# Bias rows read from a scratch tensor in HBM instead of from on-chip memory, with the queries in reverse order

## The chip, the cores and the metric

The kernel runs on all 8 cores of one Trainium2 chip. Each core handles 128 of the 1024 query tokens, reads the 512 tokens before them as well, and needs nothing from the other cores. A core has TensorE (matmuls), VectorE, ScalarE and GpSimd for element-wise work, and SyncE, which here issues every DMA. The metric is the device time in microseconds (us) of the slowest core. The kernel before takes 660.18 us, the median of three runs (657.54 to 660.28).

## The reference, cut to what matters

One block over x (1024 x 2048): RMS norm, one projection to all branches, two attentions, gates, two branch projections, an output projection, and a second norm. What the change touches is the bias of the two attentions:

```python
# A: 16 heads, chunks of 64 tokens, each attends to itself + 8 previous chunks
rel = n_prev * CHUNK + i - kk                   # query position minus key position
idx = np.clip(rel, -128, 128) + 128
sc = einsum(q, k) + rel_table[:, idx]           # (head, query, key)
sc = where(valid, sc, -1e30); p = softmax(sc)

# B: 16 query heads, 2 key/value heads, itself + 1 previous chunk, with a sink per head
bias = t5_table[t5_bucket(-rel)]                # again a function of rel alone
...
```

The bias of a head depends only on the distance between query and key. So the 128 x 256 block of biases next to the diagonal is one row of 383 numbers, shifted by one for each query. For mixer A the keys farther away all have the same clipped distance, and that constant is taken out of the row.

## The kernel before, in words

All products are done in float32 accuracy with three matmuls each: the operand is split into a rounded part (hi) and the rest (lo), and hi x hi, hi x lo and lo x hi are added. Weights come in pieces of 128 x 1024 floats (512 KB), 228 of them. For each piece SyncE loads it to one of 5 slots of `raw` (L575), ScalarE writes `w_hi` (L541), VectorE writes `w_lo` (L545), and TensorE uses both. A slot of `raw` is free once `w_lo` of its piece is written, so SyncE waits for `lo_ready` ahead of each load.

The program is written out by hand in the same order for every engine (`stage_table`). First the own tokens' first group (8 pieces) and the shared keys and values of mixer B (4 pieces). Then 16 steps; step i has a key or value tile of two pieces in four parts each (L705, positions k0 to k7; about 7 us of TensorE for a piece), and then a group of the own tokens' projection of eight pieces (L658 to L660, positions o0 to o7; about 1.4 us for a piece). Attention work for a pair of heads m is put between: `b_scores`, `a_scores` for the pair's heads 0 and 1, turns (transposes), `values`. Behind the 16 steps follow the branch projections (32 pieces) and the output projection (32 pieces).

The bias goes this way. At stage `bias_rows` (step 0, k3) TensorE makes the 16 x 384 rows of both mixers from the tables (L833, L835), and VectorE copies them to `ext_sb` (L1224), a row of a head in one partition. SyncE waits for that copy and issues the loads of the far mask (L602). Then it issues the first `load_bias_b` and `load_bias_a` (L584). Each is two DMAs, one for each head of the pair. Each of these writes 128 partitions x 256 floats, and partition p gets the window of 256 floats that starts at P - 1 - p of the head's row. GpSimd adds the near mask (L1324, L1328), and VectorE adds the bias to the scores and finds the maximum (L1187, L1174). As soon as that has been done for pair m (`max_ready`), SyncE issues the windows of pair m + 1 into the same tile: after `b_scores` for `bias_b`, after the second `a_scores` for `bias_a`. SyncE works in order, and its DMAs share one queue on each of 16 DMA engines, so window loads stand between loads of weights both on SyncE and in the queue.

The other places that the change touches: the q groups are turned to `T` in PSUM (L759), ScalarE copies them out as `head_hi` and `head_lo`, rounded (L977), and VectorE writes the differences (L1095, called from L1138). After the values, VectorE multiplies the result `O` in PSUM by the gate to `z_t` (L1212), ScalarE rounds it to `head_hi` (L1024) and VectorE writes `head_lo` (L1218).

Of the kernel before, what the change touches and what calls it, by code (L numbers as in the profile page):

```python
# [299 lines left out]
def masks(core):  # L300

    q = np.arange(P)[:, None] + core * P
    k = np.arange(CTX)[None, :] + (core + 1) * P - CTX
    out = []
    for prev in (A_PREV, B_PREV):
        qc, kc = q // CHUNK, k // CHUNK
        out.append(np.where((k >= 0) & (kc <= qc) & (kc >= qc - prev), 0.0, NEG).astype(np.float32))
    return out[A][:, :FAR], np.stack([out[A][:, FAR:], out[B][:, FAR:]], 1)


def build(nc, x_t, x_own, gain, final_gain, weights, table_a, table_b, sinks, sel_a, sel_b, far_mask, near_mask,
          ident_in, out):

    with ExitStack() as ctx:
# [154 lines left out]
        ext_made = sem("ext_made")  # L469
        ext_copied = sem("ext_copied")  # L470
        bias_a_loaded = sem("bias_a_loaded")
        bias_b_loaded = sem("bias_b_loaded")
# [83 lines left out]
        def _(sp):  # L556
# [22 lines left out]
            def load_bias(near, mixer, m, loaded):  # L579

                for a in range(2):
                    row = ext_sb[EXT_ROW[mixer] + 2 * m + a:EXT_ROW[mixer] + 2 * m + a + 1, :]
                    windows = bass.AP(row.tensor, row.offset + P - 1, [row.ap[0], [-1, P], [1, NEAR]])
                    sp.dma_start(near[:, a], windows).then_inc(loaded, 16)  # L584
# [7 lines left out]
            def tick(g, stages):  # L592
                first = g + LEAD + RAW + (LATE_RAW if g >= AT_BRANCH else 0)
                extra = LATE_RAW if g == AT_BRANCH - 1 else 0
                for n in range(first, min(first + extra + 1, PIECES)):
                    load_w(n)
                for s in stages:
                    if s[0] == "bias_rows":

                        sp.wait_ge(ext_copied, 2)  # L600
                        for a in range(2):
                            sp.dma_start(bias_a[:, a, :FAR], far_mask).then_inc(masks_ready, 16)  # L602
                        load_bias_b(0)
                        load_bias_a(0)
                    if s[0] == "a_scores" and s[2] == 1 and s[1] < PAIRS - 1:
                        sp.wait_ge(max_ready, a_use(s[1], 1) + 1)
                        load_bias_a(s[1] + 1)
                    if s[0] == "b_scores" and s[1] < PAIRS - 1:
                        sp.wait_ge(max_ready, b_use(s[1]) + 1)
                        load_bias_b(s[1] + 1)  # L610
# [307 lines left out]
        def _(act):  # L918
# [26 lines left out]
            def run(s):  # L945
# [27 lines left out]
                elif name == "own_turn":  # L973
                    kind, mixer, r = GROUPS[s[1]]
                    if kind == "q":
                        for a, rows in enumerate(pair_rows):
                            last = nc.scalar.activation(q_cross[a][rows, mixer, four_pairs(r)], T_FOUR[rows], ACT.Copy)  # L977
                        last.then_inc(turn_hi_ready, 1)
# [105 lines left out]
        def _(dve):  # L1084
# [26 lines left out]
            def run(s):  # L1111
# [22 lines left out]
                elif name == "own_turn":  # L1134
                    kind, mixer, r = GROUPS[s[1]]
                    if kind == "q":
                        pairs = four_pairs(r)
                        turn_lo(s, [(q_cross[a][pair_rows[1 - a], mixer, pairs], T_FOUR[rows], q_cross[a][rows, mixer, pairs])  # L1138
                                    for a, rows in enumerate(pair_rows)])
# [67 lines left out]
                elif name == "values":  # L1207
# [3 lines left out]
                    for a, rows in enumerate(pair_rows):  # L1211
                        last = nc.vector.tensor_tensor(z_t[rows, mixer, m], O[rows, a * P:(a + 1) * P], z_t[rows, mixer, m],  # L1212
                                                       ALU.mult)
                    last.then_inc(gated, 1)
# [202 lines left out]
```

## Time and profile before

| | |
|---|---|
| median of three runs | 660.18 us (657.54 to 660.28) |
| profiled execution, span of the slowest core (3) | 651.9 us |
| its own time around the span | the page gives none apart from the span |
| TensorE busy, VectorE busy | 592.8 us (91%), 451.3 us (69%) |
| ScalarE, GpSimd busy | 382.5 us (59%), 117.6 us (18%) |
| HBM read, mean rate | 128.08 MB, 198 GB/s |
| q1 (all DMAs of SyncE) | 133.34 MB, 79.6% of 16 engines' span |

The cores, with their spans and the longest time for which TensorE waited for `w_lo` ahead of L658:

| core | 0 | 1 | 2 | 3 | 4 | 5 | 6 | 7 |
|---|---|---|---|---|---|---|---|---|
| span, us | 650.7 | 651.1 | 651.6 | 651.9 | 650.2 | 644.9 | 650.4 | 647.6 |
| longest wait, us | 11.2 | 11.3 | 11.3 | 12.4 | 11.3 | 11.1 | 12.0 | 11.2 |

A span goes from the first to the last instruction of a core. "Busy" leaves out waiting; the busy time of the matmuls is modelled, as they are pipelined. The granted clock is given as a share of TensorE's full speed, so 1.00 is 2.4 GHz and 0.50 is 1.2 GHz. The DMA share is the part of the time for which the 16 DMA engines had a packet in work, whatever its rate.

### The profile page before, as it was taken

What the parts mean: (1) busy time and instruction counts of PE and PEld (TensorE: products, weight loads), DVE (VectorE), ACT (ScalarE), POOL (GpSimd) and SP (SyncE); (2) the same over time, 40 slices, a digit from 0 to 9 for tenths busy, and PEclk for the clock granted to TensorE, in tenths of its full rate; (3) what the DMA queues carried; (4) which work ended last, traced back from release to release, by engine and by line L of the source; (5) the groups of instructions that cost most, each with busy time, mean ns of one, the idle gap of its engine ahead of it and who ended that gap; (6) DMA issues with size and microseconds to landing.
All of it is one profiled execution on the core that took longest, in us unless ns stands there. A gap on an engine that the chain in (4) does not pass through costs nothing.

```text
span 651.9 us, 8524 instructions; the slowest of 8 cores (644.9 to 651.9 us)
## 1 busy us (share of the span) xinstructions
PE 592.8 (91%) x3300; PEld 521.1 (80%) x3300; DVE 451.3 (69%) x534; ACT 382.5 (59%) x476; POOL 117.6 (18%) x82
## 2 busy tenths in 40 slices
PE   3689929897999999999999999999999999988993
PEld 3478829796989898979899898989889898766882
DVE  4998734756475848575666757475756668999994
ACT  5647425645554655475656456574855576666783
POOL 4756700100010101011010101010110101255010
PEclk9889959998999999999999999999999999999998
DMA  8996797749486888696878777896978779999982
GB/s 260 302 292 195 47 217 129 211 150 178 161 188 157 189 152 242 104 267 108 258 117 229 164 206 175 213 260 105 276 126 235 143 224 336 301 320 309 314 291 64
DMA packets 41464, 133.88 MB, mean 205 GB/s; under 512 B 5040, under 2 KB 9552, under 8 KB 41296
## 3 DMA queue, kind: packets, MB, share of 16 engines
q1 hardware_dynamic: 41424, 133.34, 79.6%
q8 instruction: 26, 0.43, 0.3%
q14 instruction: 14, 0.11, 0.1%
HBM read 128.08 MB, written 1.05 MB: 198 GB/s over the span
## 4 chain that ended last, share of the span: by engine, by line
PE 57%; DVE 22%; DMA 7%; ACT 6%; POOL 3%; issue 3%; SPq 0%; ACTq 0%; DVEq 0%
PE ps L705 33%; DVE w_lo L545 15%; PE ps L658 6%; DMA raw<-weights_in 6%; PE ps L660 5%; PE ps L659 5%; ACT w_hi L541 4%; PE ps L745 4%; DVE x_lo L1088 2%; DMA x_land<-x_t_in 2%; DVE head_lo L1218 1%; POOL u_scaled L1338 1%; POOL mixed L1340 1%; PE ps L799 1%; DVE z_t L1212 1%
## 5 line engine op out<-in xcount | busy, mean ns | idle before, releaser
L545 DVE TENSOR_TENSOR w_lo<-raw,w_hi 128x1024 fp32r<-128x1024 f32 x198 | 255.1, 1319 | 60.0 <-ACT w_hi L541 57.1
L541 ACT ACTIVATE w_hi<-raw 128x1024 fp32r<-128x1024 f32 x198 | 204.7, 1056 | 84.0 <-DMA raw<-weights_in 71.8
L658 PE MATMUL ps<-w_hi,x_hi 128*128 128x512 f32 x256 | 105.2, 411 | 33.0 <-DVE w_lo L545 32.7
L705 PE MATMUL ps<-x_hi,w_hi 128*128 128x320 f32 x512 | 119.5, 315 | 4.4 <-DVE w_lo L545 4.4
L705 PE MATMUL ps<-x_lo,w_hi 128*128 128x320 f32 x512 | 117.7, 311 | 0.0
L705 PE MATMUL ps<-x_hi,w_lo 128*128 128x320 f32 x512 | 117.7, 311 | 0.0
L659 PE MATMUL ps<-w_lo,x_hi 128*128 128x512 f32 x256 | 101.9, 398 | 0.0
L660 PE MATMUL ps<-w_hi,x_lo 128*128 128x512 f32 x256 | 101.7, 397 | 0.0
L705 PEld LDWEIGHTS ps<-x_hi,w_hi 128*128 128x128 f32 x512 | 86.7, 191 | 6.3 <-DVE w_lo L545 5.1
L658 PEld LDWEIGHTS ps<-w_hi,x_hi 128*128 128x128 f32 x256 | 49.2, 192 | 49.3 <-DVE w_lo L545 23.9
L705 PEld LDWEIGHTS ps<-x_lo,w_hi 128*128 128x128 f32 x512 | 86.9, 191 | 0.0
L705 PEld LDWEIGHTS ps<-x_hi,w_lo 128*128 128x128 f32 x512 | 86.6, 190 | 0.0
L1328 POOL TENSOR_TENSOR bias_a<-bias_a,near_sb 128x256 f32<-128x256 f32 x16 | 20.5, 1304 | 229.6 <-DMA bias_a<-ext_sb 229.6
L660 PEld LDWEIGHTS ps<-w_hi,x_lo 128*128 128x128 f32 x256 | 49.2, 192 | 11.0
L659 PEld LDWEIGHTS ps<-w_lo,x_hi 128*128 128x128 f32 x256 | 49.4, 193 | 8.8
L1324 POOL TENSOR_TENSOR bias_b<-bias_b,near_sb 128x256 f32<-128x256 f32 x16 | 18.8, 1193 | 175.3 <-DMA bias_b<-ext_sb 175.3
L1095 DVE TENSOR_TENSOR p_lo<-ps,p_hi 128x640 fp32r<-128x640 f32 (+1 forms) x24 | 18.7, 780 | 42.4 <-ACT p_hi L1016 28.3
L545 DVE TENSOR_TENSOR w_lo<-raw_late,w_hi 128x1024 fp32r<-128x1024 f32 x30 | 43.6, 1488 | 0.8 <-ACT w_hi L541 0.3
L1024 ACT ACTIVATE head_hi<-z_t 128x128 fp32r<-128x128 f32 x16 | 5.0, 312 | 52.2 <-DVE z_t L1212 52.2
L541 ACT ACTIVATE w_hi<-raw_late 128x1024 fp32r<-128x1024 f32 x30 | 31.2, 1059 | 4.3 <-PE ps L660 4.2
L1016 ACT ACTIVATE p_hi<-ps 128x640 fp32r<-128x640 f32 x16 | 11.3, 707 | 32.9 <-PE ps L799 32.9
L1002 ACT ACTIVATE probs<-probs,small 128x640 f32<-128x640 f32 x16 | 13.3, 833 | 24.2 <-DVE small L1174 24.2
(143 smaller groups left out, 820.9 us busy)
## 6 DMA issues: line engine op xcount, KB each, us to landing
raw<-weights_in SPq DMA_DIRECT2D x198, 512.0 KB, 6.3
raw_late<-weights_in SPq DMA_DIRECT2D x30, 512.0 KB, 7.3
x_land<-x_t_in SPq DMA_DIRECT2D x10, 512.0 KB, 7.1
bias_b<-ext_sb SPq DMA_DIRECT2D x16, 128.0 KB, 10.1
bias_a<-ext_sb SPq DMA_DIRECT2D x16, 128.0 KB, 10.9
residual<-x_own_in SPq DMA_DIRECT2D x1, 1024.0 KB, 14.4
out<-y SPq DMA_DIRECT2D x4, 256.0 KB, 4.3
z_t<-final_gain_in SPq DMA_DIRECT2D x2, 256.0 KB, 8.7
```

What stands on the lines that cost most here:

```text
L541: nc.scalar.activation(w_hi[:, g % SPLIT], raw_piece(g), ACT.Copy).then_inc(hi_ready, 1)
L545: nc.vector.tensor_tensor(w_lo[:, g % SPLIT], raw_piece(g), w_hi[:, g % SPLIT].bitcast(F32), ALU.subtract).then_inc(lo_ready, 1)
L658: nc.tensor.matmul(out_ap, s_hi, m_hi, start=first, stop=False)
L659: nc.tensor.matmul(out_ap, s_hi, m_lo, start=False, stop=False)
L660: return nc.tensor.matmul(out_ap, s_lo, m_hi, start=False, stop=last)
L705: mm = nc.tensor.matmul(ps[:, KV_BANK + h, :HALF_CTX], w[:, g % SPLIT, cols], x[:, kt, h * HALF_CTX:(h + 1) * HALF_CTX], start=(kt == 0 an ...
L745: mm = nc.tensor.matmul(ps[:, bank_of(h), :width], q, k[:, cols], start=(n == 0), stop=(n == 1))
L1002: nc.scalar.activation(probs[:, :], probs[:, :], ACT.Exp, bias=neg_max[:, 0:1], scale=-1.0, accum_out=exp_sum[:, 0:1]).then_inc(exp_ready, 1)
L1088: nc.vector.tensor_tensor(x_lo[:, kts, cols], gained[:, j % 2], x_hi[:, kts, cols].bitcast(F32), ALU.subtract).then_inc(x_ready, 1)
L1095: last = nc.vector.tensor_tensor(low, whole, high.bitcast(F32), ALU.subtract)
L1324: last = nc.gpsimd.tensor_tensor(bias_b[:, a], bias_b[:, a], near_sb[:, B], ALU.add)
L1328: last = nc.gpsimd.tensor_tensor(bias_a[:, a, FAR:], bias_a[:, a, FAR:], near_sb[:, A], ALU.add)
```

## The change

The rows made at stage `bias_rows` are stored to a tensor `ext_rows` in HBM (2 mixers x 16 heads x 384 floats), and SyncE waits for both stores ahead of the first windows. All 32 window DMAs (16 for each mixer) read from there. The source pattern now steps forward from partition to partition, so partition p holds query 127 - p. For this the masks are built in reverse order of queries, the q turns read PSUM backwards along the queries, and the product with the gate reads `O` backwards, which restores the order.

```diff
--- before.py
+++ after.py
@@ -305,10 +305,18 @@
     for prev in (A_PREV, B_PREV):
         qc, kc = q // CHUNK, k // CHUNK
         out.append(np.where((k >= 0) & (kc <= qc) & (kc >= qc - prev), 0.0, NEG).astype(np.float32))
+    out = [mask[::-1] for mask in out]
     return out[A][:, :FAR], np.stack([out[A][:, FAR:], out[B][:, FAR:]], 1)
 
 
-def build(nc, x_t, x_own, gain, final_gain, weights, table_a, table_b, sinks, sel_a, sel_b, far_mask, near_mask,
+def backwards(ap):
+
+
+    *dims, (step, count) = [list(d) for d in ap.ap]
+    return bass.AP(ap.tensor, ap.offset + step * (count - 1), [*dims, [-step, count]])
+
+
+def build(nc, ext_rows, x_t, x_own, gain, final_gain, weights, table_a, table_b, sinks, sel_a, sel_b, far_mask, near_mask,
           ident_in, out):
 
     with ExitStack() as ctx:
@@ -468,6 +476,7 @@
         turn_hi_ready = sem("turn_hi_ready")
         ext_made = sem("ext_made")
         ext_copied = sem("ext_copied")
+        ext_stored = [sem(f"ext_stored{mixer}") for mixer in range(2)]
         bias_a_loaded = sem("bias_a_loaded")
         bias_b_loaded = sem("bias_b_loaded")
         bias_a_ready = sem("bias_a_ready")
@@ -579,8 +588,8 @@
             def load_bias(near, mixer, m, loaded):
 
                 for a in range(2):
-                    row = ext_sb[EXT_ROW[mixer] + 2 * m + a:EXT_ROW[mixer] + 2 * m + a + 1, :]
-                    windows = bass.AP(row.tensor, row.offset + P - 1, [row.ap[0], [-1, P], [1, NEAR]])
+                    row = ext_rows[mixer, 2 * m + a]
+                    windows = bass.AP(row.tensor, row.offset, [[1, P], [1, NEAR]])
                     sp.dma_start(near[:, a], windows).then_inc(loaded, 16)
 
             def load_bias_a(m):
@@ -598,8 +607,13 @@
                     if s[0] == "bias_rows":
 
                         sp.wait_ge(ext_copied, 2)
+                        for mixer in range(2):
+                            sp.dma_start(ext_rows[mixer], ext_sb[EXT_ROW[mixer]:EXT_ROW[mixer] + HEADS, :])\
+                                .then_inc(ext_stored[mixer], 16)
                         for a in range(2):
                             sp.dma_start(bias_a[:, a, :FAR], far_mask).then_inc(masks_ready, 16)
+                        for mixer in range(2):
+                            sp.wait_ge(ext_stored[mixer], 16)
                         load_bias_b(0)
                         load_bias_a(0)
                     if s[0] == "a_scores" and s[2] == 1 and s[1] < PAIRS - 1:
@@ -974,7 +988,8 @@
                     kind, mixer, r = GROUPS[s[1]]
                     if kind == "q":
                         for a, rows in enumerate(pair_rows):
-                            last = nc.scalar.activation(q_cross[a][rows, mixer, four_pairs(r)], T_FOUR[rows], ACT.Copy)
+                            last = nc.scalar.activation(q_cross[a][rows, mixer, four_pairs(r)], backwards(T_FOUR[rows]),
+                                                        ACT.Copy)
                         last.then_inc(turn_hi_ready, 1)
                     else:
                         nc.scalar.activation(z_t[:, mixer, four_pairs(r)], T_FOUR, ACT.Copy).then_inc(turn_taken, 1)
@@ -1135,7 +1150,8 @@
                     kind, mixer, r = GROUPS[s[1]]
                     if kind == "q":
                         pairs = four_pairs(r)
-                        turn_lo(s, [(q_cross[a][pair_rows[1 - a], mixer, pairs], T_FOUR[rows], q_cross[a][rows, mixer, pairs])
+                        turn_lo(s, [(q_cross[a][pair_rows[1 - a], mixer, pairs], backwards(T_FOUR[rows]),
+                                     q_cross[a][rows, mixer, pairs])
                                     for a, rows in enumerate(pair_rows)])
                 elif name == "vb_turn":
                     turn_lo(s, [(vb_lo[:, h, :, u], T_VB[:, :, h], vb_hi[:, h, :, u])
@@ -1209,8 +1225,8 @@
                     dve.wait_ge(turn_taken, TURN["own_turn", gate_of(GROUPS, "z", mixer, m)] + 1)
                     dve.wait_ge(values_ready, value_use(mixer, m) + 1)
                     for a, rows in enumerate(pair_rows):
-                        last = nc.vector.tensor_tensor(z_t[rows, mixer, m], O[rows, a * P:(a + 1) * P], z_t[rows, mixer, m],
-                                                       ALU.mult)
+                        last = nc.vector.tensor_tensor(z_t[rows, mixer, m], backwards(O[rows, a * P:(a + 1) * P]),
+                                                       z_t[rows, mixer, m], ALU.mult)
                     last.then_inc(gated, 1)
                 elif name == "gated_lo":
                     _, mixer, m = s
@@ -1411,6 +1427,7 @@
     nc = bacc.Bacc("TRN2", target_bir_lowering=False, num_devices=CORES, dynamic_dma_scratch_size=512)
     args = [nc.dram_tensor(k, v.shape, F32, kind="ExternalInput").ap() for k, v in in_maps[0].items()]
     out = nc.dram_tensor("out", (P, D_MODEL), F32, kind="ExternalOutput").ap()
-    build(nc, *args, out)
+    ext_rows = nc.dram_tensor("ext_rows", (2, HEADS, EXT), F32, kind="Internal").ap()
+    build(nc, ext_rows, *args, out)
     r = run_bass_kernel_spmd(nc, in_maps, core_ids=list(range(CORES)))
     return np.concatenate([r.results[c]["out"] for c in range(CORES)])[None]
```

The change moves instructions on one engine only, SyncE. The first place is stage `bias_rows`. `ext_sb` is the row tile on the chip, `ext_rows` the tensor in HBM, `raw` a slot for weights. Before:

```order
L575 DMA raw<-weights_in 128x1024 [waits lo_ready]
L602 DMA bias_a<-far_mask_in 128x384 [waits ext_copied]
L602 DMA bias_a<-far_mask_in 128x384
L584 DMA bias_b<-ext_sb 128x1x256 x2
L584 DMA bias_a<-ext_sb 128x1x256 x2
L575 DMA raw<-weights_in 128x1024 [waits lo_ready] x10
```

and in the changed kernel:

```order
L584 DMA raw<-weights_in 128x1024 [waits lo_ready]
L611 DMA ext_rows<-ext_sb 16x384 [waits ext_copied]
L611 DMA ext_rows<-ext_sb 16x384
L614 DMA bias_a<-far_mask_in 128x384 x2
L593 DMA bias_b<-ext_rows 128x256 [waits ext_stored1,ext_stored0]
L593 DMA bias_b<-ext_rows 128x256
L593 DMA bias_a<-ext_rows 128x256 x2
L584 DMA raw<-weights_in 128x1024 [waits lo_ready] x10
```

Two stores have come in ahead of the masks, and the first window load now waits for both of them. The load of weights behind the windows stands where it stood.

The second place is the next refills, of `bias_b` and then of `bias_a`, on SyncE in steps 1 and 2. Before:

```order
L584 DMA bias_b<-ext_sb 128x1x256 [waits max_ready]
L584 DMA bias_b<-ext_sb 128x1x256
L575 DMA raw<-weights_in 128x1024 [waits lo_ready] x11
L584 DMA bias_a<-ext_sb 128x1x256 [waits max_ready]
L584 DMA bias_a<-ext_sb 128x1x256
L575 DMA raw<-weights_in 128x1024 [waits lo_ready] x10
```

and in the changed kernel:

```order
L593 DMA bias_b<-ext_rows 128x256 [waits max_ready]
L593 DMA bias_b<-ext_rows 128x256
L584 DMA raw<-weights_in 128x1024 [waits lo_ready] x11
L593 DMA bias_a<-ext_rows 128x256 [waits max_ready]
L593 DMA bias_a<-ext_rows 128x256
L584 DMA raw<-weights_in 128x1024 [waits lo_ready] x10
```

Nothing has moved here; the source is another. The later refills have the same form.

## Rows read from the trace of the kernel before

**Rows 1.** The page: busy per engine, GB/s in 40 slices, the chain by line.

```profile
PE 592.8 (91%) x3300; PEld 521.1 (80%) x3300; DVE 451.3 (69%) x534; ACT 382.5 (59%) x476; POOL 117.6 (18%) x82
...
GB/s 260 302 292 195 47 217 129 211 150 178 161 188 157 189 152 242 104 267 108 258 117 229 164 206 175 213 260 105 276 126 235 143 224 336 301 320 309 314 291 64
...
PE ps L705 33%; DVE w_lo L545 15%; PE ps L658 6%; DMA raw<-weights_in 6%; PE ps L660 5%; PE ps L659 5%; ACT w_hi L541 4%; PE ps L745 4%; DVE x_lo L1088 2%; DMA x_land<-x_t_in 2%; DVE head_lo L1218 1%; POOL u_scaled L1338 1%; POOL mixed L1340 1%; PE ps L799 1%; DVE z_t L1212 1%
```

**Rows 2.** TensorE's waits, 60:100, 100:163, 163:544: total us, times, longest us.

```profile
PE ps L658 <- DVE w_lo L545: 12.4, 1, 12.4
...
PE ps L705 <- DVE w_lo L545: 3.6, 1, 3.6
PE ps L759 <- ACT tok L968: 1.2, 1, 1.2
...
PE ps L658 <- DVE w_lo L545: 4.3, 6, 0.9
```

**Rows 3.** TensorE's last matmul (timeline), then the chain: start us, us, what.

```profile
80.58 0.39 PE L660 MATMUL ps<-w_hi,x_lo 128*128 128x512 f32 x1
...
75.63 15.39 DMA raw<-weights_in
...
93.42 0.79 PE ps L658
...
96.34 5.87 PE ps L705 x36
```

**Rows 4.** SyncE's timeline, 56:100: start us, us, instruction, times.

```profile
65.73 0.80 SPq L602 DMA_DIRECT2D bias_a<-far_mask_in  x2
66.57 1.24 SPq L584 DMA_DIRECT2D bias_b<-ext_sb  x2
67.86 7.73 SPq L584 DMA_DIRECT2D bias_a<-ext_sb  x2
75.63 24.32 SPq L575 DMA_DIRECT2D raw<-weights_in  x10
```

**Rows 5.** Stretches: us, five engines' busy time (times), PEclk, DMA share, GB/s.

```profile
67.00:68.00 1.00, 1.00 (x8) 1.00 (x8) 1.00 (x2) 0.50 (x3) 0.91 (x2) 1.00 0.94 323
...
76.00:80.00 4.00, 4.00 (x21) 3.37 (x21) 3.25 (x3) 0.60 (x2) 0.81 (x2) 1.00 0.78 25
...
88.00:92.00 4.00, 0.00 (x0) 0.00 (x0) 0.00 (x0) 0.95 (x1) 1.40 (x2) 0.50 1.01 394
```

**Rows 6.** The tile ext_sb: from issue to landing of its DMAs.

```profile
DMA to landing us min/median/max: 7.2/10.9/17.8
```

**Rows 7.** Landings of far mask and output; two stretches during final_gain's broadcast.

```profile
DMA to landing us min/median/max: 2.4/2.4/2.5
...
DMA to landing us min/median/max: 3.7/4.3/4.9
...
411.00:413.00 2.00, 2.00 (x14) 1.87 (x14) 1.69 (x7) 1.90 (x3) 0.00 (x0) 1.00 1.00 319
413.00:415.00 2.00, 2.00 (x15) 2.00 (x14) 0.83 (x4) 1.91 (x5) 0.00 (x0) 1.00 0.78 173
```

**Rows 8.** Second hole: chain, one stretch, weight landings of L575 in 140:165.

```profile
147.73 9.90 DMA raw<-weights_in
...
160.03 8.13 PE ps L705 x36
...
175.17 5.28 PE ps L705 x36
...
160.00:164.00 4.00, 3.97 (x15) 3.98 (x16) 3.23 (x3) 2.91 (x3) 0.00 (x0) 0.50 0.97 272
...
DMA to landing us min/median/max: 3.6/6.8/10.9
```

**Rows 9.** The chain, 163:544: its one transfer of weights.

```profile
281.33 5.67 DMA raw<-weights_in
```

**Rows 10.** Groups by form: VectorE's reads of PSUM, whole and in two pieces.

```profile
L1212 DVE TENSOR_TENSOR z_t<-ps,z_t 64x128 f32<-64x128 f32 x32 | 9.2, 288 | 26.4 <-PE ps L660 26.2
...
L1095 DVE TENSOR_TENSOR vb_lo<-ps,vb_hi 128x128 fp32r<-128x128 f32 x4 | 0.9, 276 | 0.0
```

## The prediction, made before the changed kernel ran

> **What bounds the kernel now.** I read the page first, then the waits by stretch, the chain of waits around the longest ones, SyncE's queue there, and the DMA rates beside it. The page [rows 1] shows TensorE busy for 592.8 of 651.9 us, so the time is TensorE's work plus what it idles. On the chain by line the transfers of weights (raw<-weights_in) hold 6%, nearly 40 us. Those matter here, since the change touches transfers. The waits by stretch [rows 2] say where TensorE idles: between 60 and 163 us once for 12.4, once for 3.6 and once for 1.2 us. From 163 us to the end of the loop over the heads (544 us) no wait is over 0.9 us. The table of the cores above has the same long wait on all eight, so the slowest core is no special case.
>
> **The first hole.** The chain [rows 3] goes from the weight DMA issued at 75.63 us, which needs 15.39 us to land, over w_hi and w_lo to the matmul at 93.42 us. TensorE's last matmul ahead of it starts at 80.58. SyncE's queue [rows 4] shows that the weight is late twice over. The loads of bias_b go out at 66.57, those of bias_a at 67.86, and the second pair takes 7.73 us to issue, so the next weight leaves only at 75.63. Then it queues behind the bias data. The DMA rate [rows 5] is 25 GB/s from 76 to 80 us while the DMA engines are 0.78 busy: they are occupied and hardly move anything. By the landings, 4 x 128 KB took from 66.6 to some 84 us, 30 GB/s. What is read is a window of one row, which lies in one partition of ext_sb. Such a load lands after 7.2 to 17.8 us, 10.9 in the middle [rows 6].
>
> **The change, part by part.**
>
> *Source of the 32 window loads.* Count, bytes and packet length (1 KB) stay; the source becomes HBM. The trace has no HBM read with 1 KB packets, so I bound its rate. The load of the far mask (1.5 KB packets) lands after 2.4 us [rows 7], and the stretch in which it moves, 67 to 68 us, shows 323 GB/s [rows 5]. The broadcast of final_gain reads the same 2 KB of HBM for all 128 partitions, as the windows nearly do; while it moves, the stretches show 173 to 319 GB/s [rows 7]. The bound from below is today's 25 GB/s, for which HBM would have to be as narrow as the one partition. I take 250 GB/s, the middle of the broadcast's: 512 KB in 2.1 us instead of 17, and a pair landed after some 3 us instead of 10.
>
> *Two stores and the wait behind them.* Two stores of 24 KB go out ahead of the masks, as the first two orders in the section on the change show, at 0.4 us each like the masks' (0.80 for two, [rows 4]); then SyncE waits for both. The trace has no small store. Bounds are the far mask's 2.4 us and the output stores' longest, 4.9 us [rows 7]. SyncE's course: 65.73 + 0.8 (stores, the second out at 66.1) + 0.8 (masks); stores landed at 68.5 to 71.0; four window loads at 0.62 us (1.24 for two, [rows 4]) to 71.0 to 73.5. Queued behind this wait on SyncE are the window loads and the weights, nothing else. The first weight leaves at 71.0 to 73.5 and lands at 74.6 to 80.1: 3.6 us is the shortest landing of a weight [rows 8], and up to 3.0 us are added if 512 KB go ahead of it at 173 GB/s. TensorE would want it at 80.81 (80.58 plus one matmul's step of 0.23), and 2.4 us pass between a landing (75.63 + 15.39 = 91.02) and its matmul at 93.42, so the deadline is 78.4. Near the middle, at 77, nothing is left of the hole; at the upper end 1.7 us are.
>
> *What the first hole is worth.* 12.5 us idle. Then the clock: from 88 to 92 us it stands at 0.50 [rows 5], the lower of the two levels, after TensorE had been idle. The six matmuls from 93.42 take until 96.34, 2.9 us against 6 x 0.23 = 1.4, and the next 36 take 5.87 us [rows 3] against 5.28 for such 36 later in the same answer [rows 8]. That is 1.5 + 0.6 = 2.1 us. Together 14.6 us.
>
> *The second hole.* A refill of bias_a goes out shortly before the weight of 147.73, which lands after 9.90 us. TensorE idles 3.6 us [rows 2], the clock is 0.50 from 160 to 164 us, and the 36 matmuls from 160.03 take 8.13 instead of 5.28 us [rows 8]: 3.6 + 2.85 = 6.5 us. With the windows from HBM the weight lands after 3.6 to 6.8 us, at 151.3 to 154.5. It is wanted by 154.0, because TensorE's wait began at 156.4 (160.03 less 3.6) and 2.4 us lie between landing and matmul. So all 6.5 us go, or all but 0.5 and its clock.
>
> *The third.* The wait of 1.2 us at L759 [rows 2] lies between the two holes, in a course that starts with empty slots. Whether it is their after-effect the trace does not say; I count half, 0.6 us.
>
> *The later refills.* The other pairs slow the queue in the same way, but are issued with key and value matmuls still to come. After 163 us the chain of the loop holds one weight transfer, 5.67 us at 281.33 [rows 9], and TensorE's waits there are six of at most 0.9 us [rows 2]. I count 0, with at most 3 us more.
>
> *Queries in reverse.* The q turns on ScalarE and VectorE (four each, in halves) and the 32 products z_t read PSUM backwards; counts and bytes stay. No row has a backward read. The nearest is vb_lo, which reads 128 elements a partition in two pieces of 64 at a stride: 0.276 us, no dearer than z_t's 0.288 for 128 in one piece [rows 10]. I take 0. A gain is excluded, since the work is the same; the other end is a doubling, of which the 16 pairs of z_t can lie on the chain, 16 x 0.58 = 9.3 us. The masks are reversed ahead of the launch: nothing.
>
> **Sum.** 14.6 + 6.5 + 0.6 = 21.7 us off the profiled execution's span of 651.9 us, so 630.2. The page gives no time around the span; the median of the runs, 660.18, is 8.3 us above it, and I keep that. 660.2 - 21.7 = **638.5 us**.
>
> **Rivals.**
> (a) Only the first hole goes. For: the second weight's bounds touch its deadline, and an idle TensorE drops to the low clock again. Against: most of the interval is before the deadline. 660.2 - 14.6 = 645.6.
> (b) The windows take HBM rate from the weights. For: these move at 394 GB/s right after the hole [rows 5]. 32 x 128 KB = 4.2 MB at that rate are 10.6 us, if every byte delayed the chain. Against: the loop's slices move some 100 to 280 GB/s [rows 1]. 638.5 + 10.6 = 649. The Trainium skill (HBM Reference, Specifications) gives each core about 358 GB/s when both cores of a pair stream; an estimate by that share is 11.7 us, so 650. The stretch of 394 GB/s is over that share, so the trace does not agree with it as a ceiling over 4 us.
> (c) More goes: later waits of ScalarE for weights pull the chain too. 638.5 - 3 = 635.5.
> (d) Slower. All 128 windows of a load start within 512 bytes of one HBM row. If HBM served them one behind another, no faster than the one partition, the holes would stay and the wait for the stores would come in front: windows from 68.5 to 71.0 instead of 66.57, 1.9 to 4.4 us, say 3.2. 660.2 + 3.2 = 663.4. It decides from where 512 KB take over 13.8 us (17 less 3.2), below 38 GB/s. Against: the broadcast's 173 GB/s and more.
> (e) No change: a rate near those 38 GB/s. 660.
> (f) The backward reads double and the holes go all the same: 638.5 + 9.3 = 647.8. Only the stride of vb_lo speaks against it.
>
> **Chances.** The forecast 0.62 (its own range 636 to 643), (a) 0.12, (b) 0.05, (c) 0.08, (d) 0.05, (e) 0.04, (f) 0.04. From 634 to 647 us lie the forecast, (a) and (c), 0.82; the unknown store and window rates move the time by less than 2 us within it. A measurement here tells about 0.5% (3.3 us) from no change. Faster by more: forecast, (a), (b), (c) and (f), 0.91. Within it 0.04, slower 0.05.
>
> **What would show it.** In the profile after: SyncE's first weight behind the windows leaves at 71 to 73.5 us instead of 75.63; the window loads land in 2 to 5 us instead of 10; no stretch of the DMA between 68 and 84 us stays near 25 GB/s; TensorE has no wait over 2 us between 60 and 544 us, and its clock stays at the upper level there; the key matmuls that start at 96.34 now start near 82; L1212 keeps its 0.288 us. The forecast is wrong if the wait for the stores passes 6 us, if the windows land as slowly as before, or if another wait takes up the 14.6 us. That last would show as a span near 650 with both holes gone.

## The result, and the profile after

The changed kernel takes 636.88 us (median of four runs, 632.58 to 683.51) beside 660.23 us for the kernel before: ratio 0.9662, with a 95% interval of 0.959 to 0.9733. The four runs are 632.58, 633.49, 640.27 and 683.51 us. In a later series on another chip, with 6 runs of the changed kernel and 17 of the kernel before, it took 631.48 us and the ratio was 0.9608 (0.9553 to 0.9662). Faster was forecast, and 638.5 us.

One sentence is needed on how to read the numbers: an execution's time is the longest span of its cores plus 1.8 us, and in some executions of either kernel some cores have a lower mean clock and a longer span (0.94 and some 10 us, 0.84 and some 50 us in the run of 683.51), so "median core" below means the median span of the cores whose mean clock is 0.97 or more, and of a kernel's runs the middle one. In the profile after, cores 6 and 7 are at the lower clock, so I read core 3 on both sides. The spans of the cores after, each with its mean clock:

```profile
core 0: 626.2 us, clock 0.995
core 1: 622.3 us, clock 0.998
core 2: 627.2 us, clock 0.991
core 3: 629.6 us, clock 0.989
core 4: 628.5 us, clock 0.990
core 5: 622.7 us, clock 0.991
core 6: 638.5 us, clock 0.947
core 7: 633.4 us, clock 0.946
```

Core 3 went from 651.9 to 629.6 us, 22.3 us less. The same core's waits of TensorE after, first from 60 to 90 us, then from 90 to 534 us (total us, times, longest us), answer to [rows 2]:

```profile
PE ps L672 <- DVE w_lo L554: 1.9, 1, 1.9
PE ps L719 <- DVE kv_row L1175: 1.1, 1, 1.1
...
PE ps L773 <- ACT tok L982: 1.8, 1, 1.8
PE ps L773 <- DVE tok L1148: 1.6, 2, 1.4
PE ps L672 <- DVE w_lo L554: 0.5, 1, 0.5
```

The wait of 12.4 us has become one of 1.9 and one of 1.1. The 3.6 us are gone. The six small waits for w_lo in the loop (4.3 us) are down to 0.5. The waits for `tok` have stayed, and behind one of them the clock fell on core 3: TensorE idles 1.4 us up to 273.4 us, its clock is 0.81 from 272 to 276 and 0.76 from 276 to 280 us, and the 36 matmuls from 275.73 take 6.33 us, against 5.27 to 5.29 on the other cores. SyncE's queue on core 3 (start us, us, instruction, times), beside [rows 4]:

```profile
66.43 0.79 SPq L611 DMA_DIRECT2D ext_rows<-ext_sb  x2
67.26 0.89 SPq L614 DMA_DIRECT2D bias_a<-far_mask_in  x2
68.48 0.80 SPq L593 DMA_DIRECT2D bias_b<-ext_rows  x2
69.32 0.90 SPq L593 DMA_DIRECT2D bias_a<-ext_rows  x2
70.27 9.72 SPq L584 DMA_DIRECT2D raw<-weights_in  x5
```

The queue is free at 70.27 instead of 75.63, and the wait for the stores has cost 0.3 us (68.15 to 68.48). The landings of the two stores on core 3 (shortest, median, longest):

```profile
DMA to landing us min/median/max: 1.5/1.6/1.6
```

and of the five weights that are issued from 69 to 80 us:

```profile
DMA to landing us min/median/max: 7.2/7.8/11.0
```

The longest, 11.0 us, is the first weight, the one issued at 70.27. The stretches of core 3 beside [rows 5] (five engines' busy time, clock, DMA share, GB/s) show the reason:

```profile
68.00:70.00 2.00, 2.00 (x16) 2.00 (x15) 2.00 (x5) 0.21 (x2) 1.92 (x3) 1.00 0.65 195
70.00:72.00 2.00, 2.00 (x16) 1.92 (x15) 0.40 (x3) 0.27 (x1) 1.91 (x2) 1.00 1.01 82
72.00:74.00 2.00, 2.00 (x10) 1.65 (x9) 1.86 (x2) 1.87 (x3) 1.85 (x3) 1.00 0.83 63
74.00:76.00 2.00, 2.00 (x11) 1.65 (x10) 2.00 (x2) 1.38 (x3) 1.92 (x2) 1.00 0.92 125
76.00:78.00 2.00, 2.00 (x13) 1.72 (x12) 2.00 (x3) 1.32 (x2) 2.00 (x2) 1.00 0.98 220
```

The windows now move at 63 to 125 GB/s (70 to 76 us). That is two to five times the 25 to 30 GB/s of before, but it is far from the 250 GB/s that the prediction took. The chain on core 3 before has these two groups of 36 matmuls around the first hole,

```profile
65.24 5.28 PE ps L705 x36
...
103.91 5.27 PE ps L705 x36
```

and the chain after, which answers to [rows 3] and [rows 8] as well, has

```profile
65.97 5.28 PE ps L719 x36
...
74.89 8.26 DMA raw<-weights_in
...
86.38 5.52 PE ps L719 x36
...
93.58 5.28 PE ps L719 x36
...
158.15 5.27 PE ps L719 x36
```

From these the gain can be followed. The start at 65.24 us stands at 65.97 after, so the changed kernel is 0.7 us behind there. The 36 matmuls from 103.91 start at 93.58, 10.3 us earlier: the first hole has given 11.1 us. Those from 175.17 start at 158.15, 17.0 earlier: 6.7 us more, of which 6.1 come between the matmuls just ahead of the second hole (138.14 before, 127.24 after) and those behind it. The same group is 17.1 us earlier at 231.62 (214.53), 17.4 at 352.28 (334.93), 18.8 at 411.65 (392.84) and 19.5 at 470.48 (450.97). The end is 22.3 us earlier. So 5.3 us come in small pieces behind 175 us.

### The profile page after: what moved, and what is told of

Its sections match the earlier page's. It is cut to its first block, busy times and chain, and to the rows that moved or that the text cites. A ratio compares the mean times of both kernels' runs of the same rounds, so it can differ in the third digit from the quotient of the medians.

```text
span 638.5 us, 8527 instructions; the slowest of 8 cores (622.3 to 638.5 us)
## 1 busy us (share of the span) xinstructions
PE 601.1 (94%) x3300; PEld 533.3 (84%) x3300; DVE 437.8 (69%) x534; ACT 382.6 (60%) x476; POOL 103.5 (16%) x82
## 4 chain that ended last, share of the span: by engine, by line
PE 72%; DVE 12%; DMA 6%; ACT 4%; POOL 3%; issue 2%; SPq 1%; ACTq 0%; DVEq 0%
PE ps L719 33%; PE ps L672 10%; PE ps L674 10%; PE ps L673 10%; DVE w_lo L554 7%; PE ps L759 4%; DMA raw<-weights_in 3%; DMA x_land<-x_t_in 2%; DVE x_lo L1103 2%; ACT w_hi L550 2%; POOL u_scaled L1354 1%; PE ps L813 1%; POOL mixed L1356 1%; PE ps L773 1%; PE ps L820 1%
## 5 line engine op out<-in xcount | busy, mean ns | idle before, releaser
L554 DVE TENSOR_TENSOR w_lo<-raw,w_hi 128x1024 fp32r<-128x1024 f32 x198 | 251.1, 1296 | 55.2 <-ACT w_hi L550 52.3
L719 PE MATMUL ps<-x_hi,w_hi 128*128 128x320 f32 x512 | 121.4, 319 | 0.5 <-DVE w_lo L554 0.5
L719 PE MATMUL ps<-x_lo,w_hi 128*128 128x320 f32 x512 | 119.8, 316 | 0.0
L719 PE MATMUL ps<-x_hi,w_lo 128*128 128x320 f32 x512 | 119.7, 316 | 0.0
L674 PE MATMUL ps<-w_hi,x_lo 128*128 128x512 f32 x256 | 103.3, 404 | 0.0
L719 PEld LDWEIGHTS ps<-x_hi,w_hi 128*128 128x128 f32 x512 | 89.1, 197 | 1.9 <-DVE w_lo L554 0.7
L719 PEld LDWEIGHTS ps<-x_lo,w_hi 128*128 128x128 f32 x512 | 89.2, 197 | 0.0
L719 PEld LDWEIGHTS ps<-x_hi,w_lo 128*128 128x128 f32 x512 | 89.0, 196 | 0.0
L1344 POOL TENSOR_TENSOR bias_a<-bias_a,near_sb 128x256 f32<-128x256 f32 x16 | 13.7, 876 | 226.8 <-DMA bias_a<-ext_rows 226.8
L1340 POOL TENSOR_TENSOR bias_b<-bias_b,near_sb 128x256 f32<-128x256 f32 x16 | 13.2, 846 | 170.3 <-DMA bias_b<-ext_rows 170.3
```

The source lines that it names most:

```text
L554: nc.vector.tensor_tensor(w_lo[:, g % SPLIT], raw_piece(g), w_hi[:, g % SPLIT].bitcast(F32), ALU.subtract).then_inc(lo_ready, 1)
L674: return nc.tensor.matmul(out_ap, s_lo, m_hi, start=False, stop=last)
L719: mm = nc.tensor.matmul(ps[:, KV_BANK + h, :HALF_CTX], w[:, g % SPLIT, cols], x[:, kt, h * HALF_CTX:(h + 1) * HALF_CTX], start=(kt == 0 an ...
L1340: last = nc.gpsimd.tensor_tensor(bias_b[:, a], bias_b[:, a], near_sb[:, B], ALU.add)
L1344: last = nc.gpsimd.tensor_tensor(bias_a[:, a, FAR:], bias_a[:, a, FAR:], near_sb[:, A], ALU.add)
```

## The experiments

### Is it the source or the order of queries?

```diff
-                    row = ext_rows[mixer, 2 * m + a]
-                    windows = bass.AP(row.tensor, row.offset, [[1, P], [1, NEAR]])
+                    row = ext_sb[EXT_ROW[mixer] + 2 * m + a:EXT_ROW[mixer] + 2 * m + a + 1, :]
+                    windows = bass.AP(row.tensor, row.offset, [row.ap[0], [1, P], [1, NEAR]])
# (and without the two stores and the waits for them)
```

> The queries stand in reverse order and the windows step forward, but they are still read from the row tile on the chip; there are no stores and no wait for them. Theory: the whole gain is from the source, so this runs like the kernel before, 660 us, ratio 0.995 to 1.005, with the hole of 11 to 12 us and window loads landing after about 10.9 us. Rival: the direction of the step over partitions or the reversed reads have a part in it, then the ratio is under 0.99 or the landing is under 8 us.

Its time is 662.52 us, in a series where the kernel before had 662.61. There is no interval for it. Its median core is at 648.5 us (648.0 to 649.5 in four runs), that of the kernel before in the same series at 648.2 (647.4 to 649.2 in seven). On core 3 TensorE's longest waits for w_lo, and then the landing of the row tile's DMAs, are those of the kernel before:

```profile
PE ps L667 <- DVE w_lo L554: 36.8, 17, 12.3
...
PE ps L714 <- DVE w_lo L554: 4.4, 2, 3.6
```

```profile
DMA to landing us min/median/max: 7.1/10.9/17.8
```

The order of the queries alone gives nothing. The source does it.

The other side of the question is what the backward reads cost:

```diff
-    out = [mask[::-1] for mask in out]
...
-    *dims, (step, count) = [list(d) for d in ap.ap]
-    return bass.AP(ap.tensor, ap.offset + step * (count - 1), [*dims, [-step, count]])
+    return ap
```

> The changed kernel without the reversal: PSUM is read forward for the q turns and z_t, the masks are in the old order, and each query gets the bias of its mirror image (that part of the output is other than the reference's). Theory: backward reads cost nothing, so ratio 0.96 to 0.97 as for the change, and z_t takes 0.288 us as with the backward read. Rival: backward reads cost up to 9 us, then the ratio is 0.955 or less and z_t is shorter.

It took 629.76 us, ratio 0.9522 (0.9499 to 0.9545). Its span on core 3 is 625.2 us. The ratio is under the 0.96 expected and under the rival's 0.955, but the kernel before stood at 660 to 661 us in the runs that count of this series, and at 652.9 to 655.1 in part of the next one's, so ratios of two series aren't to be compared to a per cent. What compares are the instructions. The group z_t with the backward read (the changed kernel), then with the forward one, both on core 3:

```profile
L1228 DVE TENSOR_TENSOR z_t<-ps,z_t 64x128 f32<-64x128 f32 x32 | 9.2, 288 | 23.9 <-PE ps L674 23.7
```

```profile
L1226 DVE TENSOR_TENSOR z_t<-ps,z_t 64x128 f32<-64x128 f32 x32 | 9.2, 288 | 24.6 <-PE ps L672 24.3
```

288 ns each way, and 288 before the change [rows 10]. ScalarE's q turns took 594 and 588 ns backward, 593 and 588 forward. The changed kernel was run again later ("Can the rest of the first hole be had?" below): its median core is at 626.8 us, 1.8 above the 625.0 of this one, and by what was expected of it that would speak for a cost. But the two ran on different chips. Each against the kernel before in its own series, they are 22.6 us (649.4 less 626.8) and 23.2 us (648.2 less 625.0) below it. A difference of under 1 us is left open; no instruction is longer.

### Two holes, or one and its after-effect?

```diff
-                    row = ext_rows[mixer, 2 * m + a]
-                    windows = bass.AP(row.tensor, row.offset, [[1, P], [1, NEAR]])
+                    if m == 0:        # the other kernel: if m:
+                        row = ext_rows[mixer, 2 * m + a]
+                        windows = bass.AP(row.tensor, row.offset, [[1, P], [1, NEAR]])
+                    else:
+                        ...           # the window of ext_sb, stepping forward
```

> The changed kernel, but only the first four windows come from HBM; the refills come from the row tile. Theory (the gain is the sum of two holes and a drift, each with its own loads): only the first hole's 11 us go, 649 us, ratio 0.983, and the second hole of 3.6 us with its slow clock is still there. Rival: the second hole is an after-effect of the first (slots left empty), then it goes as well and this is near 642, ratio 0.972.

> The reverse: the first four windows come from the row tile, the refills from HBM. Theory: the first hole stays whole at 11 to 12 us of idle TensorE, the second one and the drift of some 4 to 5 us go: about 649 us, ratio 0.983. Rival: the drift behind 163 us seen between the two profiles is no effect of the refills, then only the second hole goes, 653.5, ratio 0.990.

The first took 641.43 us, ratio 0.9696 (0.9651 to 0.9741). The second took 657.15, without a ratio. The times alone would speak for the rival in the first case (642), but the 660 us from which both expectations start have cores at the lower clock in them, and the first kernel's runs have none. The waits settle it. TensorE's waits from 100 to 163 us on core 3 with only the first windows from HBM:

```profile
PE ps L723 <- DVE w_lo L554: 3.3, 1, 3.3
PE ps L777 <- ACT tok L986: 1.1, 1, 1.1
PE ps L676 <- DVE w_lo L554: 0.9, 1, 0.9
```

and from 60 to 163 us with only the refills from HBM:

```profile
PE ps L676 <- DVE w_lo L554: 13.8, 1, 13.8
PE ps L777 <- ACT tok L986: 0.6, 1, 0.6
```

The second hole stands without the first, and the first without the second. The median cores of the series add up as well:

| kernel | median core, us | lowest and highest of its runs |
|---|---|---|
| before | 648.2 | 647.4 to 649.2 (7 runs) |
| only the order changed | 648.5 | 648.0 to 649.5 (4) |
| first windows from HBM | 636.8 | 635.4 to 637.9 (4) |
| refills from HBM | 637.1 | 635.8 to 639.3 (6) |
| all from HBM, forward reads | 625.0 | 624.8 to 625.1 (4) |

The first windows are worth 11.4 us and the refills 11.1, together 22.5; both at once give 23.2. The small pieces behind 163 us belong to the refills too: the waits for w_lo from 163 to 544 us on core 3 sum to 3.2 us where these come from the row tile, and to 0.3 where they come from HBM (4.3 in [rows 2]).

### What do the slow reads hold, a queue or the DMA engines?

The kernel before, with all window loads issued by ScalarE:

```diff
-                        load_bias_b(0)       # SyncE, stage bias_rows
-                        load_bias_a(0)
...
+                elif name == "bias_rows":    # ScalarE
+                    act.wait_ge(ext_copied, 2)
+                    load_bias_b(0)
+                    load_bias_a(0)
# (refills: behind ScalarE's exponential of the same pair)
```

> The kernel before, windows from the row tile in the old direction, but all window loads are issued by ScalarE (behind its exponential) and so stand in a DMA queue of their own. Theory (the weights are late because they stand in one queue with the windows, and SyncE with them): the weights pass, although the DMA engines share their time; TensorE's holes of 11 and 3.6 us shrink to under 3 us in all and the time is near 640 us. Rival (the DMA engines themselves are held by the slow reads): the rate stays near 30 GB/s while windows move, the holes stay, 655 to 660 us.

653.24 us, ratio 0.9927 (0.9882 to 0.9973). That is 13 us away from the theory's 640 and 2 us below the rival's range, so the rival has the better of it, and the trace shows where. The loads have a queue of their own, q10, apart from the weights in q1 (packets, MB, share of 16 engines):

```profile
q1 hardware_dynamic: 36816, 129.14, 62.3%
q10 hardware_dynamic: 4608, 4.20, 17.5%
```

3% of the bytes take 17.5 of the 80% in which the engines are at work. A weight that leaves on q1 beside a refill on q10 needs 9.15 us where the one of [rows 8] needed 9.90. The chain on core 3, and then two stretches around it:

```profile
145.10 9.15 DMA raw<-weights_in
...
156.65 7.08 PE ps L684 x36
```

```profile
144.00:148.00 4.00, 4.00 (x22) 3.33 (x21) 4.00 (x5) 3.21 (x4) 0.00 (x0) 1.00 0.81 27
148.00:152.00 4.00, 4.00 (x19) 3.33 (x18) 3.08 (x4) 1.13 (x2) 0.00 (x0) 1.00 0.77 43
```

The engines are 0.81 busy at 27 GB/s with the weight at the head of its own queue: the weight ahead of it left at 136.9 us and landed 3.2 us later, while the two loads of the refill left at 141.5 and 142.0 on q10. So the slow reads hold the DMA engines, and a second queue beside them does not free these. TensorE's waits for w_lo from 66 to 175 us, of which the second line is the second hole:

```profile
PE ps L637 <- DVE w_lo L545: 9.2, 3, 5.3
PE ps L684 <- DVE w_lo L545: 3.3, 1, 3.3
```

That hole is 3.3 us where it was 3.6, and its matmuls are at the low clock again (7.08 us for 36). At the first place the block has only changed its engine: ScalarE's issue of the second pair takes 7.37 us there, as SyncE's did, and its split of the weights stands behind it.

```profile
66.09 1.27 ACTq L903 DMA_DIRECT2D bias_b<-ext_sb  x2
67.39 7.37 ACTq L903 DMA_DIRECT2D bias_a<-ext_sb  x2
```

TensorE waits there twice, 5.3 and 3.0 us, instead of once 12.4, with a blocked ScalarE in place of a blocked SyncE; so at this place the kernel does not separate the queue from the engines. The median core is at 647.6 us against 649.4 of the kernel before in the same series, 1.8 less.

### Why are the windows from HBM at 63 to 125 GB/s?

Three theories: packets of 1 KB, starts off a boundary, or 128 reads of the same 1.5 KB. Three kernels, each with one line changed:

```diff
-                    windows = bass.AP(row.tensor, row.offset, [[1, P], [1, NEAR]])
+                    # apart, aligned; the second kernel: COLS - 1 instead of COLS
+                    windows = bass.AP(weights.tensor, weights.offset + (4 * m + 2 * mixer + a) * P * COLS, [[COLS, P], [1, NEAR]])
+                    # the third kernel: the same 1 KB for all partitions
+                    windows = bass.AP(row.tensor, row.offset, [[0, P], [1, NEAR]])
```

> The changed kernel, but the windows are 1 KB pieces of the weights in HBM that lie 4096 bytes apart, each at a multiple of 4 KB, instead of overlapping windows of a row; so the bias values are other numbers. In the change 512 KB of windows moved at some 82 to 94 GB/s (70 to 76 us). Three theories for that: packets of 1 KB are slow in themselves (then it is under 110 GB/s here too), all reads hit the same 1.5 KB of HBM (then over 200 here), or the starts lie off a boundary by multiples of 4 bytes (then over 200 here as well).

> As the one before, but the pieces lie 4092 bytes apart, so their starts fall on every multiple of 4 bytes, as in the change. If alignment sets the rate: under 120 GB/s while windows move and landings like the change's (4.1 us median, 10.3 longest on core 3). If the shared row does: as the aligned one.

> The changed kernel, but all 128 partitions read the same 1 KB of the row, from its start (so each query gets the same bias). If the shared row sets the rate: under 120 GB/s while windows move. If alignment does: over 200 GB/s and the first weight behind the windows lands within 7 us.

The landings of the five weights issued behind the first windows on core 3, for pieces apart and aligned, apart and unaligned, and for the same row:

```profile
DMA to landing us min/median/max: 4.8/5.6/6.5
```

```profile
DMA to landing us min/median/max: 4.9/5.9/6.6
```

```profile
DMA to landing us min/median/max: 6.6/7.2/11.0
```

With the pieces apart the first weight lands at least 4.4 us earlier, whatever the alignment. With the same 1 KB for all, aligned, it takes 11.0 us, exactly the change's. The stretch from 72 to 74 us shows 59 GB/s there. The four windows themselves land after 5.7 and 5.8 us at most with the pieces apart, after 9.1 with the same 1 KB and after 10.3 in the change. So neither the packets nor the boundaries set the rate; that the reads meet in one small piece of HBM does. The stretches of the two kernels with pieces apart do not show "over 200" throughout (190, 89 and 284 GB/s from 70 to 76 us in the first, 90, 223 and 285 in the second); why one of them stands lower in each is open.

The whole time hardly follows. With the pieces apart TensorE is busy for 38.3 to 38.8 us from 60 to 100 us on all eight cores, and on some cores of the changed kernel for only 37.0. Yet the fastest runs of the two took 631.74 and 630.36 us, where the six runs of the changed kernel on the same chip took 629.95 to 634.38. So few runs exclude a large gain, but not one of 1 us.

Two more kernels use this: each row is stored in several copies, and neighbouring partitions read from different ones. They also tell whether the place (the weights' tensor instead of `ext_rows`) had a part in it, as they read from `ext_rows` again.

```diff
-                    row = ext_rows[mixer, 2 * m + a]
-                    windows = bass.AP(row.tensor, row.offset, [[1, P], [1, NEAR]])
+                    row = ext_rows[mixer, 2 * m + a, 0]
+                    windows = bass.AP(row.tensor, row.offset, [[COPIES, P // COPIES], [EXT + 1, COPIES], [1, NEAR]])
# (and each of the two stores writes its 16 rows COPIES times)
```

> The changed kernel with each row stored four times in HBM, and neighbouring partitions reading their windows from different copies. Theory (windows are slow because many reads hit one row of HBM; 59 to 93 GB/s with one row, all gone with 128 separate places): the windows land in under 7 us at the start against 9 to 10, the first weight behind them in under 8.5 us against 11. The stores carry 98 KB each and take up to 1 us more. The time falls by 1 us at most against the changed kernel's ratio of 0.961, since TensorE's rest of the hole is 2 to 3 us on most cores. Rival: reading from four places in one small tensor is no faster, then the first weight still takes 10 us or more.

With four copies the five weights on core 3 land after

```profile
DMA to landing us min/median/max: 6.0/6.2/6.4
```

and the first four windows after 5.3 us at most, against 10.3; the first weight takes 6.4 us. The stores land after 2.8 to 3.0 us (core 6), 1.3 to 1.4 more than the single ones, where up to 1 was expected. The theory holds for the transfers. The time is 654.43 us beside 676.29 for the kernel before, without an interval; all eight cores of this chip had a mean clock of 0.87 to 0.95 in both kernels, so a microsecond more or less can't be read from it.

### Can the rest of the first hole be had?

```diff
+                    if s == ("row_factors", 3):     # one piece of weights later, no more at bias_rows
                         for mixer in range(2):
                             sp.wait_ge(ext_stored[mixer], 16)
                         load_bias_b(0)
                         load_bias_a(0)
```

> The changed kernel with the first four windows (and the wait for the stores) one piece later on SyncE, behind the next load of weights instead of ahead of it. Theory: what is left of the first hole (1.9 and 1.1 us on core 3) is that weight's 11.0 us in the queue behind 512 KB of windows; it then lands before 76 us and 2 to 3 us go against the changed kernel. Rival: the windows only move the lateness to the next two weights, which stand behind them now, and the time stays within 1 us.

> The changed kernel once more, on the chip of the two kernels beside it, as their reference. Ratio 0.955 to 0.97, median core near 626 us. If the backward reads of PSUM cost something (rival to: nothing), its median core stands 1 us or more above the 624.9 us that the kernel with forward reads had.

631.55 us, ratio 0.9616 (0.9562 to 0.9669), beside 631.48 and 0.9608 (0.9553 to 0.9662) for the changed kernel in the same series. The rival holds. Over the eight cores TensorE's busy time from 60 to 100 us is 36.5 to 38.8 us, as it is in the changed kernel (37.0 to 38.8), so the 2 to 3 us that were expected are not there. The waits say where they went. The one for w_lo is at most 0.4 us on every core now, where the changed kernel has 0.3 to 1.8. But five of the eight cores wait 2.7 to 3.5 us for `kv_row` in its place (0.4 to 1.9 in the changed kernel). Core 0's wait from 60 to 100 us, and the weight to which its chain goes back from there:

```profile
PE ps L720 <- DVE kv_row L1176: 2.8, 1, 2.8
```

```profile
75.40 7.98 DMA raw<-weights_in
```

It is the first weight behind the windows, and needs 7.98 us to land. Only cores 1, 3 and 6 have no wait over 0.9 us there. The lateness moved on to the next weight. The last kernel joins both ideas, with eight copies:

> Eight copies, and the first windows one piece later on SyncE, behind the next load of weights. Theory: neither that weight nor the two behind it are late, TensorE's waits from 60 to 100 us fall under 1.5 us on core 3, and the ratio is 0.957 or less. Rival: these 2 us are given back to the next wait (for keys and values, or for VectorE), and the ratio stays at 0.961.

654.34 us, on the same chip as four copies without the shift and the same time, without an interval. The waits on core 3 from 60 to 100 us come to 0.9 us, as expected, but the clock was 0.93 in that stretch and TensorE asks for its weights later, so this doesn't count as shown. No version was measured to be faster than the changed kernel.

## Why the prediction came out right, and which of its steps did not

- **The place and the mechanism: right.** SyncE held up and the weights queued behind 25 GB/s reads were the cause of both holes. The kernels with half of the change each show the two parts apart.
- **The first hole, 14.6 us: it gave 11.1.** The step that failed is the bound of the landings behind the windows. The first weight was to leave at 71.0 to 73.5 and land at 74.6 to 80.1; it left at 70.27 and landed at 81.25. The window rate was taken from the broadcast of final_gain, 173 to 319 GB/s, and was 63 to 125. In the broadcast's stretches weights were in the queue too, so they were no measure of reads of one row alone. The step also followed only one weight. The key matmuls were to start near 82 and started at 86.38, and the chain to them goes over a later weight, which left at 74.89 and needed 8.26 us.
- **The stores: dearer in the forecast.** Bounds of 2.4 to 4.9 us; measured 1.5 to 1.6. The four window issues took 0.42 us each on average, not 0.62. By both the weight left 2.0 us ahead of the middle of its bounds, while its landing took 11.0 us instead of 3.6 to 6.6.
- **The second hole, 6.5 us: 6.1 to 6.7.** As worked out, the low clock included.
- **The third, 0.6 us: nothing.** The wait for `tok` stayed (1.8 us after, 1.2 before), so it was no after-effect of the holes.
- **The later refills, 0 with at most 3: up to 5.3.** This term was mis-sized. The six waits of up to 0.9 us were read and counted as no loss, but they came from late weights. They vanish where the refills come from HBM (0.3 us) and stay where they do not (3.2 us). What of the last 1.8 us, behind the group that starts at 504.39 before and at 483.86 after, is the change and what is scatter the runs don't tell.
- **Backward reads, 0: right** for each instruction, to the nanosecond for z_t.
- **The clock: it did not stay at the upper level everywhere.** On core 0 its mean is 0.94 from 60 to 90 us, where TensorE waits 2.3 us. The drop at 272 us on core 3, with 1.4 us of idling, made 36 matmuls 1.05 us longer. Neither was foreseen.
- **The sum, 21.7 us: 22.3 on core 3, and 22.6 between the median cores of the later series.** It is so close because the misses cancel: 3.5 us less from the first hole, 0.6 less from the third and 0.7 from the later start, and 5.3 more behind 175 us.
- **The time around the span, 8.3 us: wrong, and here luck comes in.** It is 1.8 us. The rest of the 8.3 was that the runs of the median had cores at a lower mean clock and the profiled one had not. With 1.8 the same sum would have given 651.9 + 1.8 - 21.7 = 632.0. The median of 636.88 lies halfway between 633.49 and 640.27, as the run of 683.51 counts in it. The two other runs, 632.58 and 633.49, and the later 631.48 are all below the forecast's own range of 636 to 643. So the gain was foretold and the absolute number was hit by chance.
- **Rivals.** (c), more goes in the later loop, was in part true and made up for the smaller first hole. (d), HBM serves the windows one behind another, had the right mechanism at a weaker size: 63 GB/s and more, above the 38 from which it would have decided. (b) rested on the sheer bytes, and these did not show: the loop became faster and not slower. The Trainium skill (HBM Reference, Specifications) gives about 358 GB/s a core with both of a pair streaming. The stretches after a hole go to 394 here and to 410 in the same-row kernel (82 to 84 us), so over a few us a core of this case goes above it; whether the other core of its pair was streaming in the same microseconds these stretches do not tell.

## What to carry to other kernels

A transfer that reads from one partition can cost the DMA engines far more time than its bytes say (here 3% of the bytes held them for 17.5 of 80%): look for stretches with a high DMA share and few GB/s, and ask which load stands behind them or beside them. At the second hole another queue did not help and another source did; a round trip over HBM with 24 KB stores cost under 2 us here. And if many partitions read the same row of HBM, that is again slow: the four windows landed after up to 10.3 us from one row, and after up to 5.8 from pieces that lie apart. Last, a transfer that has become faster need not shorten the kernel: look for the next weight in line, and compare the median core and not one core.

## What the runs showed of the hardware that I had not expected

- Of the four first DMAs of 128 KB from one partition the second pair holds up its issuer for 7.4 to 7.9 us, SyncE (all eight cores before) and ScalarE alike; the first pair takes 1.2 to 1.3.
- A window load issued from the row tile takes 0.58 us of its engine in the middle, one from HBM 0.38 to 0.43, and one from HBM in copies 0.61 to 0.63 (1.22 and 1.25 us for two). The last has one dimension more in its source, as the row tile's has.
- GpSimd's additions of the near mask to bias_a became shorter, on core 3 from 1304 to 738 ns, with the same shape, and on the eight cores from 1301 to 1312 down to 738 to 889. They stand elsewhere in time now; what they met before, I have not tried to find out.
